# Two transformer blocks in float32 on one core: seven products of halves in the first feed-forward too, modulation sums on GpSimd, rotary tables made early

## The chip, the cores and the metric

The kernel runs on one core of one Trainium2 chip. The metric is the device time of one execution in microseconds. The engines are named as the profile names them: PE is TensorE's matmul, PEld its weight load, DVE is VectorE, ACT is ScalarE, POOL is GpSimd, SP is SyncE. SBUF is the on-chip memory, PSUM the buffer that matmuls add up in.

## What is computed

1024 tokens of width 1024 go through two blocks, all in float32. The reference, cut to what matters here:

```python
def hybrid_layer(x, ...):                       # first block
    ...                                         # mixer: dilated attention beside a gated unit
    h = rms_norm(x, g_pre_ffn)
    f = jnp.square(jax.nn.relu(h @ w_ff1)) @ w_ff2      # 1024 -> 4096 -> 1024
    return x + rms_norm(f, g_post_ffn)

def second_block(x, c, positions, w_ada, ...):
    mod = silu(c) @ w_ada + b_ada               # 6 x 1024 modulation values: shifts, scales, gates
    sh1, sc1, gt1, sh2, sc2, gt2 = split(mod, 6)
    h = _rmsnorm(x, g_mix) * (1 + sc1) + sh1
    q, k, v, qi, ki, wi, cu = split(h @ w_in)
    q, k, qi, ki = _partial_rope(..., positions)        # cos and sin of positions * inv_freq
    ...                                         # sparse attention, convolution, output projection
    h = _rmsnorm(x, g_mlp) * (1 + sc2) + sh2
    u = jnp.square(jax.nn.relu(h @ w_up))
    x = x + gt2 * (u @ w_down)
```

## The kernel before

Activations lie feature by feature: a tile is 128 features x 1024 tokens, a half is 512 tokens. Each float32 product is three matmuls of rounded parts: high weight x high operand, high x low, low x high. ACT makes a high part by a copy into the rounded type, DVE makes the low part by subtracting it. A weight slab (128 x 1024) comes by DMA from SP into one of two buffers `raw`.

**First feed-forward** (`ffn(FFN1, 0, ...)`, loops over four groups). A group is eight products up (`XH`, `XL` against `whi`, `wlo`, `product`, L1505) and eight products down (`UH`, `UL`). Each product has 48 matmuls of 512 columns. DVE scales and rectifies the tile of an up product (L2359), ACT squares it and makes `UH`, DVE makes `UL`. The down result is added to `XT` by DVE (L2379).

Beside it runs the modulation `mod = silu(c) @ w_ada`, 48 chunks of 128 columns: POOL loads a chunk (`ada_load`, L819), multiplies it by `silc` (L830), DVE sums its eight slices (`tensor_reduce`, L2344) into `RED`, and PE sums over partitions with one column of ones (`ada_sum`, L1774). The order on DVE and PE is fixed: one such sum behind each up product and behind every second down product.

**Second feed-forward** (`FF_UNITS`, L137 and on). Here the product down is taken with seven products of halves (Strassen-Winograd) where the usual way takes eight. The hidden width is cut into 8 parts of four tiles. An up tile is four units of 12 matmuls (`up_unit`, L2006). A part has four pairs of output tiles; each pair has seven units `(pair, q)` of six matmuls (`pair_unit`, L2025). The order of units is written out: in a part, `up(next, 0..2)`, `(0,0)`, `up(next, 3)`, then for each pair p: q = 1, 2, 3, 4, then q = 0 of pair p+1 (for the last pair one up unit), then 5, 6; then the rest of three up tiles.

- Four of the seven weights are sums of quarters of the slab, made by POOL (`weight_sums`, L931, L934, L936), the others are quarters as loaded.
- The weights' parts live in a ring of `RING` = 10 places (`RH`, `RL`). The weights for unit r are made when unit r-10 is done: ACT copies (`unit_high`, L1430), DVE subtracts (`unit_low`, L2704).
- The bank of each finished pair unit is added to `XT` by DVE (`read_bank`, L2716). In DVE's program unit i's `read_bank` stands first, and then the `unit_low` for which unit i made room. PE waits for reads: unit q = 4 of a pair for the read of its q = 1, q = 1 for that of q = 0, q = 5 for q = 3, q = 6 for q = 4.
- Operands of the seven products are sums of the squared tile's halves, split into `UOH` (ACT) and `UOL` (DVE) in `operand_high` and `operand_low` (L2728, L2733, L2740, L2745), written out at fixed units in `TILES_AT`.

**Between the two blocks** comes the norm of the feed-forward (its sums of squares on PE, L1548; statistics back through DVE and ACT; the scale spread over PSUM by PE, L1571), the residual, another norm and the input projection `IN2`. PE is kept busy by idle matmuls (`fill`, L1538). The rotary angles are computed by DVE beside the last group (`angles`, 128 x 1024), cosine and sine by ACT before `IN2` (L1237), and DVE's `rope` uses `COS` and `SIN` behind each product of `IN2`.

Of the kernel before, what the change touches and what calls it, by code (L numbers as in the profile page):

```python
# [14 lines left out]
F32 = mybir.dt.float32  # L15
# [8 lines left out]
P = 128  # L24
# [5 lines left out]
DH = 64  # L30
# [102 lines left out]
RING = 10  # L133
# [45 lines left out]
FF_SLAB_AT = {slab: at for at, slab in enumerate(FF_SLABS)}  # L179
LAST_OF_SLAB = [max(at for at, unit in enumerate(RING_UNITS) if unit[:2] == slab) for slab in FF_SLABS]  # L180
# [18 lines left out]
def build(nc, slabs, ada, xT, vecs, lnrow, sgu_wT, rel_bias, positions, consts, hot, outT, dbg=None):  # L199
# [69 lines left out]
    UH = at("UH", [P, KT_N, S], A_R, F32R)  # L269
    UL = at("UL", [P, KT_N, S], A_R + 32768, F32R)  # L270
    RELU = at("RELU", [P, S], A_R + 65536)
    USQ = at("USQ", [P, S], A_R + 65536 + 4096)
    RBS = at("RBS", [P, S], A_R + 65536 + 4096)
    ADA = [at(f"ADA{b}", [P, KT_N, P], A_R + 65536 + 8192 + 4096 * b) for b in range(2)]
    RED = [at(f"RED{b}", [P, P], A_R + 65536 + 16384 + 512 * b) for b in range(2)]
# [4 lines left out]
    RL = at("RL", [P, RING, UNIT_COLS], A_R + 69632, F32R)  # L280
    RH = at("RH", [P, RING, UNIT_COLS], A_WHI + 4096, F32R)
    WSUM = [at(f"WSUM{b}", [P, 4, UNIT_COLS], at_b) for b, at_b in enumerate((A_WHI, A_R + 79872))]
    assert A_R + 79872 + 4096 <= nc.sbuf_usable_end and A_WHI + 14336 <= A_XT
# [64 lines left out]
    tab_spill = nc.dram_tensor("tab_spill", [HEADS * N_TABLE], F32, kind="Internal").ap()  # L348
    tiled = lambda t: t.rearrange("(k p) t -> p k t", p=P)
# [62 lines left out]
    first_scaled = sem("first_scaled")  # L412
# [7 lines left out]
    usq_ready, u_hi, u_split = sem("usq_ready"), sem("u_hi"), sem("u_split")  # L420
    ada_loaded = [sem(f"ada_loaded{b}") for b in range(2)]
    ada_prod, ada_red, mod_col, mod_ready = sem("ada_prod"), sem("ada_red"), sem("mod_col"), sem("mod_ready")
    silc_ready = sem("silc_ready")
    pos_loaded, angle_ready, rope_ready = sem("pos_loaded"), sem("angle_ready"), sem("rope_ready")
# [188 lines left out]
    def _(sp):  # L613
# [47 lines left out]
        load_pairs(0, first_loop)  # L661
# [33 lines left out]
    def _(pool):  # L695
# [242 lines left out]
        for pair in range(PAIRS):  # L938
            weight_sums(pair)
# [1901 lines left out]
```

## Time and profile before

| | us |
|---|---|
| median of 3 runs | 2700.1 |
| lowest, highest | 2698.31, 2714.0 |
| the profiled execution | 2707.75 |
| its span, from first to last instruction | 2705.9 |
| PE busy | 2585.9 (96%) |
| DVE, ACT, POOL busy | 1539.8 (57%), 979.8 (36%), 421.6 (16%) |
| mean granted clock of PE | 0.974 |

The profiled execution lies 7.65 us over the median. Matmuls overlap in the records (a matmul of 512 columns shows some 390 ns, and the next one starts some 227 ns after it), so time per matmul is taken from the start of one to the start of the next. The granted clock is a share of full speed: 1.0 is 2.4 GHz, 0.5 is 1.2 GHz.

### The profile page before, as it was taken

What the parts mean: (1) busy time and instruction counts of PE and PEld (TensorE: products, weight loads), DVE (VectorE), ACT (ScalarE), POOL (GpSimd) and SP (SyncE); (2) the same over time, 40 slices, a digit from 0 to 9 for tenths busy, and PEclk for the clock granted to TensorE, in tenths of its full rate; (3) what the DMA queues carried; (4) which work ended last, traced back from release to release, by engine and by line L of the source; (5) the groups of instructions that cost most, each with busy time, mean ns of one, the idle gap of its engine ahead of it and who ended that gap; (6) DMA issues with size and microseconds to landing.
All of it is one profiled execution on the core that took longest, in us unless ns stands there. A gap on an engine that the chain in (4) does not pass through costs nothing.

```text
span 2705.9 us, 29849 instructions
## 1 busy us (share of the span) xinstructions
PE 2585.9 (96%) x11258; PEld 2058.4 (76%) x11258; DVE 1539.8 (57%) x2107; ACT 979.8 (36%) x1460; POOL 421.6 (16%) x393
## 2 busy tenths in 40 slices
PE   7999999989999999999998998899999999999985
PEld 5888677877888888888874786665778888888874
DVE  5242676365334243345657988775456666666655
ACT  4111466233112021122225586545334444334431
POOL 0000454002112121121000311110001111111111
PEclk9999799999999999999899999999999999999997
DMA  4111111233223222232310111000211111111111
GB/s 167 47 47 43 36 62 35 78 112 122 74 82 96 76 86 86 78 96 68 148 36 8 36 55 39 6 8 20 101 39 53 42 54 48 63 55 47 47 46 63
DMA packets 54355, 169.51 MB, mean 63 GB/s; under 512 B 7527, under 2 KB 11111, under 8 KB 54183
## 3 DMA queue, kind: packets, MB, share of 16 engines
q1 hardware_dynamic: 36496, 103.75, 12.0%
q0 software_dynamic: 17728, 63.98, 7.0%
q8 instruction: 87, 1.43, 0.2%
q14 instruction: 44, 0.36, 0.0%
HBM read 151.52 MB, written 12.68 MB: 61 GB/s over the span
## 4 chain that ended last, share of the span: by engine, by line
PE 83%; DVE 8%; ACT 4%; issue 4%; DMA 0%; SPq 0%; DVEq 0%; POOL 0%; ACTq 0%; POOLq 0%
PE G L1505 38%; PE G L2006 13%; PE TP L2025 11%; PE G L1525 4%; PE TP L1936 2%; ACT TK L1281 2%; PE G L1854 1%; PE G L1706 1%; PE TP L1727 1%; PE TP L1677 1%; PE G L1870 1%; PE TP L1548 1%; PE TP L1571 1%; ACT T L1267 1%; PE TP L1732 1%
## 5 line engine op out<-in xcount | busy, mean ns | idle before, releaser
L1505 PE MATMUL G<-XH,whi 128*128 128x512 f32 x1232 | 389.3, 397 | 1.9 <-ACT T L1267 1.1
L1505 PE MATMUL G<-XL,whi 128*128 128x512 f32 x1232 | 380.8, 390 | 0.0
L1505 PE MATMUL G<-XH,wlo 128*128 128x512 f32 x1232 | 380.4, 390 | 0.0
L962 ACT ACTIVATE whi<-raw 128x1024 fp32r<-128x1024 f32 x119 | 125.3, 1053 | 417.4 <-PE G L1505 378.4
L1505 PEld LDWEIGHTS G<-XH,wlo 128*128 128x128 f32 x1232 | 231.9, 188 | 49.0
L1505 PEld LDWEIGHTS G<-XL,whi 128*128 128x128 f32 x1232 | 231.8, 188 | 49.0
L1505 PEld LDWEIGHTS G<-XH,whi 128*128 128x128 f32 x1232 | 228.8, 189 | 52.7 <-issue 6.0
L2716 DVE SCALAR_TENSOR_TENSOR XT<-TP,mod,XT 128x512 f32<-128x512 f32 x224 | 167.8, 750 | 56.7 <-PE TP L2025 56.7
L2065 DVE TENSOR_TENSOR wlo<-raw,whi 128x1024 fp32r<-128x1024 f32 x107 | 130.9, 1224 | 114.1 <-ACT whi L962 113.8
L2025 PE MATMUL TP<-UOH,RH 128*128 128x512 f32 x448 | 175.3, 391 | 6.8 <-issue 6.8
L2025 PE MATMUL TP<-UOL,RH 128*128 128x512 f32 x448 | 175.0, 391 | 0.0
L2025 PE MATMUL TP<-UOH,RL 128*128 128x512 f32 x448 | 175.0, 391 | 0.0
L2704 DVE TENSOR_TENSOR RL<-raw,RH 128x256 fp32r<-128x256 f32 x216 | 96.6, 450 | 129.7 <-ACT RH L1430 129.7
L2006 PE MATMUL G<-XH,RH 128*128 128x512 f32 x512 | 158.0, 390 | 3.3 <-DVE XL L2114 3.3
L1505 PE MATMUL G<-UH,whi 128*128 128x512 f32 x512 | 159.2, 392 | 0.0
L1505 PE MATMUL G<-UL,whi 128*128 128x512 f32 x512 | 157.7, 389 | 0.0
L2006 PE MATMUL G<-XL,RH 128*128 128x512 f32 x512 | 157.7, 389 | 0.0
L1505 PE MATMUL G<-UH,wlo 128*128 128x512 f32 x512 | 157.7, 389 | 0.0
L2006 PE MATMUL G<-XH,RL 128*128 128x512 f32 x512 | 157.6, 389 | 0.0
L1430 ACT ACTIVATE RH<-raw 128x256 fp32r<-128x256 f32 x216 | 89.0, 415 | 186.7 <-PE TP L2025 119.2
L931 POOL TENSOR_TENSOR WSUM<-raw 128x512 f32<-128x512 f32 x32 | 42.6, 1331 | 638.5 <-DMA raw<-slabs 622.0
L1205 ACT ACTIVATE RELU<-RELU 128x1024 f32<-128x1024 f32 x32 | 34.0, 1062 | 243.0 <-DVE RELU L2359 225.1
(340 smaller groups left out, 4708.6 us busy)
## 6 DMA issues: line engine op xcount, KB each, us to landing
raw<-slabs SPq DMA_DIRECT2D x183, 512.0 KB, 3.5
ADA<-ada POOLq DMA_DIRECT2D x48, 512.0 KB, 3.8
x_spill<-XT POOLq DMA_DIRECT2D x2, 4096.0 KB, 14.3
BIAS<-tab_spill POOLq DMA_DIRECT2D x8, 960.0 KB, 5.0
XT<-xT SPq DMA_DIRECT2D x8, 512.0 KB, 9.1
XRE<-xT POOLq DMA_DIRECT2D x8, 512.0 KB, 3.8
XRE<-x_spill POOLq DMA_DIRECT2D x8, 512.0 KB, 3.7
XT<-x_spill POOLq DMA_DIRECT2D x1, 4096.0 KB, 14.5
```

Source lines behind the costliest of these rows:

```text
L931: pool.tensor_tensor(out[:, 0:2, :], quarter[:, 2, :].unsqueeze(1).broadcast_to([P, 2, UNIT_COLS]), quarter[:, 0:4:3, :], ALU.subtract).th ...
L962: act.activation(whi[b][:, :, :].rearrange("p k n -> p (k n)"), raw[b][:, :], ACT.Copy).then_inc(hi_ready, 1)
L1281: t_counted.inc(act.activation((TK1, TK2)[t_counted.n % 2][:, 0:w], SC[:, score_at(TOPK_TILE + n):score_at(TOPK_TILE + n + 1)], ACT.Sign, ...
L1430: act.activation(RH[:, r % RING, :], unit_source(unit), ACT.Copy).then_inc(unit_hi, 1)
L1505: last = pe.matmul(G[b][:, half, :], w[b][:, k, :], x[:, k, half * HALF:(half + 1) * HALF], start=(at_k == 0 and n == 0), stop=(at_k == KT ...
L1525: last = pe.matmul(G[b][:, half, :], w[b][:, k, :], x[:, k, half * HALF:(half + 1) * HALF], start=(at_k == 0 and n == 0), stop=(at_k == KT ...
L1936: pe.matmul(TP[1][:, u % 2, :], VO2[r][:, c, :], PT2[n % 4][:, :], start=(c == 0), stop=(c == i)).then_inc(p2_used, 1)
L2006: last = pe.matmul(G[b][:, half, :], w[:, j * P:(j + 1) * P], x[:, k, half * HALF:(half + 1) * HALF], start=(k == 0 and at_n == 0), stop=( ...
L2025: last = pe.matmul(bank_of(pair, q), w[:, sub * P:(sub + 1) * P], x[:, op, sub, :], start=(q in (0, 2, 3) and sub == 0 and at_n == 0), sto ...
L2065: dve.tensor_tensor(wlo[b][:, :, :].rearrange("p k n -> p (k n)"), raw[b][:, :], whi[b][:, :, :].bitcast(F32).rearrange("p k n -> p (k n)" ...
L2704: dve.tensor_tensor(RL[:, r % RING, :], unit_source(unit), RH[:, r % RING, :].bitcast(F32), ALU.subtract).then_inc(unit_lo, 1)
L2716: dve.scalar_tensor_tensor(out=out, in0=bank_of(pair, q), scalar=mod[:, 40 + m:41 + m], in1=out, op0=ALU.mult, op1=ALU.add).then_inc(bank_ ...
```

## The change

1. The first feed-forward uses the units of the second: `ffn(w)` in every engine's program takes w = 0 or 1. Its matmuls down go from 8 to 7 for each pair of tiles and part. For w = 0 the tile is scaled by DVE (`tile_scaled`). The first four tiles of w = 0 are only rectified at first, and scaled, squared and split behind `up(3,0)` to `up(4,1)`, once the norm's scale is there.
2. The ring has 8 places in place of 10, in both feed-forwards. `weight_sums` is four subtractions of 256 columns (before: one of 512, two of 256). Two of them overwrite quarters of the slab; the last one waits for the low part of unit q = 2. The third now has to be there for q = 1 (`SUM_BY`).
3. The modulation's sums move from DVE to POOL, in half chunks (`ada_chunk`), and stand in POOL's program between the weight sums: one chunk behind each of the first three pairs of a part, the rest of seven behind the fourth. The first load waits until the operands of part 0 are made. PE takes the columns behind up tiles 1, 2 and 3 of each later part.
4. The rotary angles are made on 128 x 64 in the first block's input projection, go to DRAM, and are fetched by POOL into `COS` and `SIN` before `IN2`.
5. At the end of the first feed-forward the sums of squares are those of the second (two tiles for each pair).

```diff
-RING = 10
+RING = 8
-    SUM_OF = {1: 2, 3: 0, 4: 1, 6: 3}
-    SUM_BY = {1: 2, 3: 1, 4: 1, 6: 3}
-    RAW_OF = {0: 0, 2: 1, 5: 3}
+    SUM_OF = {1: 1, 4: 0}
+    SUM_BY = {1: 3, 3: 2, 4: 1, 6: 4}
+    RAW_OF = {0: 0, 2: 1, 3: 2, 5: 3, 6: 1}
...
+ADA_SUMS = {(k, j): n for k in range(1, FF_PARTS) for j, n in ((1, 2 if k == FF_PARTS - 1 else 3), (2, 2), (3, 2))}
...
+    for unit, stages in (((3, 0), ((0, -1), (0, 0), (1, -1), (0, 1))), ((3, 1), ((1, 0), (0, 2), (2, -1), (1, 1))),
+                         ((3, 2), ((1, 2), (2, 0), (2, 1))), ((3, 3), ((3, -1), (2, 2), (3, 0))),
+                         ((4, 0), ((3, 1),)), ((4, 1), ((3, 2),))):
+        TILES_AT[0].setdefault(UNIT_AT[(UP,) + unit], []).extend(stages)
...
+        def weight_sums(w, pair):                       # POOL
+            ...
+            pool.tensor_tensor(out[:, 0, :], quarter[:, 2, :], quarter[:, 3, :], ALU.subtract).then_inc(sums_made, 1)
+            pool.wait_ge(sums_made, made + 1)
+            pool.tensor_tensor(quarter[:, 2, :], quarter[:, 2, :], quarter[:, 0, :], ALU.subtract).then_inc(sums_made, 1)
+            pool.wait_ge(sums_made, made + 2)
+            pool.tensor_tensor(out[:, 1, :], quarter[:, 3, :], quarter[:, 2, :], ALU.subtract).then_inc(sums_made, 1)
+            pool.wait_ge(sums_made, made + 3)
+            pool.wait_ge(unit_lo, w * N_PREPARED + RING_AT[(PAIR, pair, 2)] + 1 - FIRST_PREPARED)
+            pool.tensor_tensor(quarter[:, 1, :], quarter[:, 1, :], out[:, 1, :], ALU.subtract).then_inc(sums_made, 1)
+        def ada_chunk(a):                               # POOL
+            for b in range(2):
+                half = ADA[:, b, :, :]
+                ...
+                pool.tensor_tensor(half, half, silc[:, b * KT_N // 2:(b + 1) * KT_N // 2].unsqueeze(2).broadcast_to([P, KT_N // 2, P]),
+                                   ALU.mult).then_inc(ada_step, 1)
+                ...
+                pool.tensor_tensor(half[:, 0:2, :], half[:, 0:2, :], half[:, 2:4, :], ALU.add).then_inc(ada_step, 1)
+                ...
+                if b == 0:
+                    pool.tensor_tensor(RED[a % 4][:, :], half[:, 0, :], half[:, 1, :], ALU.add).then_inc(red_made, 1)
+                else:
+                    pool.tensor_tensor(RED[a % 4][:, :], RED[a % 4][:, :], half[:, 0, :], ALU.add).then_inc(red_made, 1)
+                    pool.tensor_tensor(RED[a % 4][:, :], RED[a % 4][:, :], half[:, 1, :], ALU.add).then_inc(red_made, 1)
+                if a + 1 < ADA_N:
+                    ada_load(a + 1, b)
-        ada_load(0, 0)
-        ada_load(1, 1)
-        with pool.Fori(0, 22) as t:
-            ...
+        for pair in range(PAIRS):
+            weight_sums(0, pair)
+            if pair == 0:
+                pool.wait_ge(op_lo, LOWS_OF_PART)
+                ada_load(0, 0)
+                ada_load(0, 1)
+            part, last = pair // FF_TILES, pair % FF_TILES == FF_TILES - 1
+            due = ADA_FIRST.get((part + 2, 1), ADA_N) if part < FF_PARTS - 1 else ADA_N
+            for _ in range(due - chunk if last else min(1, due - chunk)):
+                ada_chunk(chunk)
+                chunk += 1
...
+            for at_u in range(first, N_UNITS):          # DVE, ffn(w)
+                kind, n, v = FF_UNITS[at_u]
+                if kind == PAIR:
+                    read_bank(w, n, v)
+                for r in PREPARE_AT.get(at_u, ()):
+                    unit_low(w, r)
+                for n_tile, stage in TILES_AT[w].get(at_u, ()):
+                    operand_low(w, n_tile, stage)
...
-        act.wait_ge(angle_ready, 2)
-        for tab, angle in zip((COS, SIN), ANG):
-            act.activation(tab[:, :], angle[:, :], ACT.Sin).then_inc(rope_ready, 1)
-        act.wait_ge(rope_ready, 2)
+        for tab, rest in ((COS, 1.0), (SIN, 0.0)):      # POOL, behind the write of x_spill
+            pool.memset(tab[:, :], rest).then_inc(rot_filled, 1)
+        ...
+        for n, tab in enumerate((COS, SIN)):
+            for first in (0, ROT_ROWS, DH, DH + ROT_ROWS):
+                pool.dma_start(tab[first:first + ROT_ROWS, :], rot_spill[n]).then_inc(rot_loaded, 16)
```

## Rows read from the trace of the kernel before

**Rows 1.** The page: engine busy time, and the chain by line.

```profile
PE 2585.9 (96%) x11258; PEld 2058.4 (76%) x11258; DVE 1539.8 (57%) x2107; ACT 979.8 (36%) x1460; POOL 421.6 (16%) x393
PE G L1505 38%; PE G L2006 13%; PE TP L2025 11%; PE G L1525 4%; PE TP L1936 2%; ACT TK L1281 2%; PE G L1854 1%; PE G L1706 1%; PE TP L1727 1%; PE TP L1677 1%; PE G L1870 1%; PE TP L1548 1%; PE TP L1571 1%; ACT T L1267 1%; PE TP L1732 1%
```

**Rows 2.** Chain in time order (start, length, what): two feed-forwards and the norm between.

```profile
598.72 8.45 PE G L1525 x36
...
772.35 11.01 PE G L1505 x48
...
949.42 11.17 PE G L1505 x48
...
1303.66 1.79 PE TP L1548 x16
...
1377.90 1.72 PE TP L1824 x4
...
2141.16 34.00 PE TP L2025 x150
...
2222.76 34.00 PE TP L2025 x150
```

**Rows 3.** Groups by line: shapes, count, busy, mean ns of one, idle before.

```profile
L1505 PE MATMUL G<-UH,whi 128*128 128x512 f32 x512 | 159.2, 392 | 0.0
L2025 PE MATMUL TP<-UOH,RH 128*128 128x512 f32 x448 | 175.3, 391 | 6.8 <-issue 6.8
L2728 DVE TENSOR_TENSOR UOL<-TILE,UOH 128x512 fp32r<-128x512 f32 (+1 forms) x80 | 78.6, 1000 | 0.0
L2359 DVE SCALAR_TENSOR_TENSOR RELU<-G,RBS 128x1024 f32<-128x1024 f32 x28 | 34.3, 1224 | 95.5 <-PE G L1505 95.5
```

**Rows 4.** The same view, POOL alone, with the DMA issues of the modulation.

```profile
L830 POOL TENSOR_TENSOR ADA<-ADA,silc 128x1024 f32<-128x1024 f32 x44 | 84.1, 1912 | 14.5 <-DMA ADA<-ada 13.8
L931 POOL TENSOR_TENSOR WSUM<-raw 128x512 f32<-128x512 f32 x32 | 42.6, 1331 | 638.5 <-DMA raw<-slabs 622.0 <-DVE RL L2704 16.6
L819 POOL DMA_DIRECT2D ADA<-ada x48 | 28.0, 584 | 525.6 <-DVE RED L2344 524.0 <-DVE XL L2288 1.6
```

**Rows 5.** DMA issues: KB each, median us from issue to landing.

```profile
ADA<-ada POOLq DMA_DIRECT2D x48, 512.0 KB, 3.8
x_spill<-XT POOLq DMA_DIRECT2D x2, 4096.0 KB, 14.3
```

**Rows 6.** Timeline of DVE between pair units, second feed-forward.

```profile
2149.36 0.75 DVE L2716 SCALAR_TENSOR_TENSOR XT<-TP,mod,XT 128x512 f32<-128x512 f32 x1 [0.28 <-PE TP L2025]
2150.03 0.41 DVE L2704 TENSOR_TENSOR RL<-raw,RH 128x256 fp32r<-128x256 f32 x1
```

**Rows 7.** Timelines of POOL and of DVE where both work at once.

```profile
2120.98 1.29 POOL L931 TENSOR_TENSOR WSUM<-raw 128x512 f32<-128x512 f32 x1 [10.91 <-DMA raw<-slabs]
2123.23 1.07 POOL L936 TENSOR_TENSOR WSUM<-raw,WSUM 128x256 f32<-128x256 f32 x1
2121.51 1.05 DVE L2704 TENSOR_TENSOR RL<-raw,RH 128x256 fp32r<-128x256 f32 x1 [2.55 <-ACT RH L1430]
...
2142.87 0.74 POOL L936 TENSOR_TENSOR WSUM<-raw,WSUM 128x256 f32<-128x256 f32 x1
```

**Rows 8.** PE's waits in 600:665 and 2600:2706: us in total, times, longest.

```profile
PE TP L1774 <- DVE RED L2344: 2.4, 1, 2.4
...
PE TP L2025 <- issue: 6.8, 1, 6.8
PE TP L1548 <- DVE SSQF L2075: 4.6, 1, 4.6
```

**Rows 9.** Stretches after such waits: us, PE, PEld, DVE, ACT, POOL busy, clock, DMA.

```profile
659.00:662.00 3.00, 2.80 (x7) 2.25 (x8) 0.72 (x2) 2.11 (x2) 2.07 (x2) 0.50 0.54 193
2627.00:2630.00 3.00, 3.00 (x8) 2.32 (x8) 0.56 (x2) 0.37 (x1) 0.00 (x0) 0.50 0.00 0
```

**Rows 10.** Timeline of ACT before IN2.

```profile
1346.38 1.04 ACT L1237 ACTIVATE SIN<-ANG 128x1024 f32<-128x1024 f32 x1
```

More of the change, by code:

```diff
@@ L847, in _ @@
+        assert chunk == ADA_N
         pool.wait_ge(spilled, 16)
@@ L1802, in _, with unit_parts, up_unit @@
-        ffn(FFN1, 0, 16)
+        def unit_parts(w, unit, xh, xl):
+            at_r = RING_AT[unit] % RING
+            return ((RH[w][:, at_r, :], xh), (RH[w][:, at_r, :], xl), (RL[:, at_r, :], xh))
+        def up_unit(w, n, v):
+            base = FF_BASE[w]
+            b, r = (base + n) % 2, RING_AT[(UP, n, v)]
+            if n < 2 and v == 0:
+                pe.wait_ge(lo_ready, base + n + 1)
+                pe.wait_ge(psum_free[b], (base + n) // 2 + 1)
+            elif n >= 2:
+                pe.wait_ge(unit_lo, w * N_PREPARED + r + 1 - FIRST_PREPARED)
+                if v == 0 and w == 0 and n - 2 >= SCALED_LATE:
+                    pe.wait_ge(scaled, n - 1)
+                elif v == 0:
+                    pe.wait_ge(relued, SCALED_LATE * w + n - 1)
+            for j in range(2):
+                k = 2 * v + j
+                if n == 0:
+                    pe.wait_ge(x_split, FF_SPLITS[w] + k + 1)
+                for at_n, (wt, x) in enumerate(unit_parts(w, (UP, n, v), XH, XL)):
+                    for half in range(2):
+                        last = pe.matmul(G[b][:, half, :], wt[:, j * P:(j + 1) * P], x[:, k, half * HALF:(half + 1) * HALF],
+                                         start=(k == 0 and at_n == 0), stop=(k == KT_N - 1 and at_n == 2))
+            last.then_inc(unit_done, 1)
@@ new lines, in ada_sums, with ffn @@
+        def ada_sums(part, j):
+            pe.wait_ge(bank_read, EVICTED_BY[(FF_TILES * part - 1, 5)])
+            first = ADA_FIRST[(part, j)]
+            for a in range(first, first + ADA_SUMS[(part, j)]):
+                pe.wait_ge(red_made, 3 * a + 3)
+                pe.matmul(TP[1][:, 1, a:a + 1], RED[a % 4][:, :], ones[:, 0:1], start=True, stop=True,
+                          skip_group_check=True).then_inc(col_made, 1)
+        def ffn(w):
+            for kind, n, v in FF_UNITS:
+                if kind == PAIR:
+                    pair_unit(w, n, v)
+                    continue
+                up_unit(w, n, v)
+                if w == 0 and (n, v) == (2, 2):
+                    norm_stat(KT_N, SSQ)
+                if w == 0 and (n, v) == (2, 3):
+                    norm_spread()
+                if w == 0 and v == 3 and divmod(n, FF_TILES) in ADA_SUMS:
+                    ada_sums(*divmod(n, FF_TILES))
@@ L2751, in _ @@
[L2751 to L2762 removed]
+        ffn(1)
```

735 lines of the change are left out of this document (328 added, 407 removed).

## The prediction

> **What bounds the kernel now.** I read the page first. PE is busy 96% of the span, and the three largest lines of the chain are its matmuls [rows 1]. So I asked the chain in time order for the two feed-forwards and for what lies between them [rows 2]. The reader is to see one matmul line behind another. The first feed-forward, from 598.72 to 1303.66, takes 704.9 us. One part of the second, from pair unit to pair unit, takes 2222.76 - 2141.16 = 81.60 us for 192 matmuls up and 168 down, 0.2267 us each: PE waits for nothing there. Then I looked at what PE waits for at the two openings and ends [rows 8], and, because the change moves work to POOL, at POOL's and DVE's own rows [rows 4, 6, 7].
>
> **Products removed.** The matmuls down are counted in three lines of equal count: 512 in the first feed-forward, 448 in the second [rows 3]. The change takes away 3 x 64 = 192 matmuls: 192 x 0.2267 = **-43.5 us**.
>
> **Opening and columns.** Of the old 704.9 us, 3012 matmuls (the 60 that ran before 598.72 left out of 3072) take 682.8. The other 22.1 are: 48 column sums, by a group's 949.42 - 772.35 = 177.07 us less 768 x 0.2267 = 174.1, so 3.0 for 12 and 11.9 in all [rows 2]; about 5 of stall where the first four tiles are scaled (a wait of 2.4 us on `RED`, then PE at clock 0.5 [rows 8, 9]); and about 5 for the norm's statistics and spread. Columns taken two and three at a time should save 3; the spread behind `up(2,3)` hides its wait of about 1.6; the old stall goes: **-9.6 us**.
>
> The new opening has its own stall. `(0,1)` of part 0 needs nine low parts of operands, and DVE begins with them only after the scale and `up(3,0)`. From the start of `up(3,0)` PE has eight up units and one pair unit, 8 x 2.72 + 1.36 = 23.1 us. DVE has in that time four scalings of 1.22, nine lows at a mean of 1.0 [rows 3], six sums of like sizes (6), ten `RL` at 0.41 [rows 6], and begins 3 us late: 27.0 us, and about one of waits on ACT: 27.8. Stall 4.7, and 1.8 for the clock, which fell to 0.5 for over 3 us behind both waits of this size [rows 8, 9]: **+6.5 us** (bounds: 0 if the work packs perfectly, 10).
>
> **End.** The last part's operands stand directly before their use. The second feed-forward shows this as PE's wait of 6.8 us, with PE at 0.5 behind it: +8.6. At its end PE waits 4.6 us for the squares of two tiles [rows 8, 9]; before, the first one began its columns at once: +5. Together **+13.6 us** (bounds 8 and 18).
>
> **Ring of 8 in the second feed-forward.** DVE shows 0.28 us of idle per pair unit of 1.36 [rows 6]; preparing 8 units ahead leaves 7 x 1.36 = 9.5 us for 1.1 us of work. 0 (bounds 0 and 4). **Rotary tables:** cosine and sine ended at 1347.4 [rows 10], before PE's spread did, and the angles lay beside products: taking both away gives 0. POOL's eight fetches stand behind the 4 MB write of 14.3 us [rows 5] that begins near 1338: some 1360, and the first `rope` is due at 1377.9 [rows 2]. 0; if this cover went, some us at `rope`. The angles on 64 columns in the first projection are 15 small operations beside products of 10.9 us: 0 (bounds 0 and 3).
>
> **Modulation on POOL: the term that decides.** A chunk is two products of 512 columns, two sums of 256 and three of 128, with seven gaps of about 0.08 between them and two DMA issues of 0.584 [rows 4]. POOL took 0.74 us for 256 columns [rows 7], 1.33 for 512 and 1.91 for a product of 1024 [rows 4]: about 0.18 fixed and 2.2 ns a column for a sum. So 1.05, 0.74, 0.46: 2 x 1.05 + 2 x 0.74 + 3 x 0.46 + 0.56 + 1.17 = 6.7 us. Alone, that is. Beside DVE it is longer: DVE's `RL` took 1.05 in place of 0.41 where POOL's 2120.98 ran, and POOL's own 256 columns 1.07 in place of 0.74 beside DVE [rows 6, 7]. Five `RL` fall into a chunk, each holding it up some 0.2: 7.7 us (bounds 6.7 and 8.7).
>
> The Trainium skill, "SBUF — State Buffer", "Who interferes with whom", says that a VectorE instruction with two SBUF inputs and a GpSimd instruction that reads SBUF exclude each other for the whole instruction. The rows agree; by it a chunk is 7.7 and the forecast stands, without it 6.7 and the sum below would be 23 us lower. Its "Perfetto Trace Analysis", "Optimizing Scalar/DVE Operations", adds that moving work between these two may not help.
>
> Now the queue. POOL's order is: sums 1 to 3 of pair p+1 only after chunk p, and chunk p only after sum 4 of pair p, which waits for the low part of `(p,2)`. `(p+1,1)` needs sum 3. If that is late, ACT's copy stands still, and DVE's `unit_low` stands still in front of the next `read_bank`. PE goes three units on, and stops at the unit that needs that read. So PE has 2 us of grace, not 8 units.
>
> A middle part, t = 0 at the start of `(0,1)`. Pair 0's chunk runs before t = 0, in the up units, and costs nothing. `(1,2)` is prepared behind `(0,1)`: low part at 2.45; sum 4 at 3.4; chunk to 11.1; three sums (0.74 + 0.08 each, and 0.2 for DVE) 13.75; copy and low part of `(2,1)` 14.65; the read 15.3. PE needs it at 10 x 1.36 = 13.6: 1.7 late. From there one round is 0.4 + 0.85 + 7.7 + 2.65 + 0.9 + 0.7 = 13.2 us, while PE's is 7 x 1.36 = 9.5: 3.7 late for pair 3. The four chunks behind pair 3 fall into 43.5 us of up units: nothing. So 5.4, and half the time 1.8 for the clock: 6.3 for each of parts 1 to 6, 38 us. Part 7 has no chunks.
>
> In part 0 the loads wait for the last operand, 0.6 after `(0,1)` starts: issue and landing 3.8 [rows 5], chunk to 12.0, sums 14.65, read 16.25, needed at 4.1: 12.2, clock 1.8, and two rounds more (1.9 and 3.7): 20 us. **+58 us** for all parts. Bounds: with 6.7 a chunk 3.0 per part and 17 in part 0, 35 us; with 8.7, 9 and 25, 80 us. A gain is excluded here: DVE's sums cost PE nothing before but the 2.4 us counted above. I take the middle, as the rows with both engines at work are those that this stage will have.
>
> **Sum.** -43.5 - 9.6 + 6.5 + 13.6 + 58 = +25.0 us. On the profiled 2707.75 that is 2732.8; it lies 7.65 over the median of the runs, and on 2700.1 it gives **2725 us**.
>
> **Rivals.**
> - *POOL keeps up.* The products gain and nothing waits for sums: 2700.1 - 33 = 2667 us. For it: POOL was 16% busy, and 48 chunks and 32 weight sums are 48 x 7.7 + 32 x 3.5 = 480 us of some 670. Against it: the order puts a whole chunk between a pair's sums and the next pair's, and the average doesn't help there. It decides if a chunk takes under 4 us.
> - *Only part 0 waits, and chunks are near 6 us.* 17 + 6 x 2 = 29 us: 2696 us.
> - *DVE becomes the bound of the pair stage.* Its 1.08 us of 1.36 per unit [rows 6] leave 0.28, and a wait of 0.3 to 0.6 behind each POOL operation eats it. 0.1 us over in 18 of 28 units of 7 parts is 13 us, and with chunks of 8.7 (+22) 2760 us. For it: the rows with both engines. Against it: a unit's read has 2 us of grace.
> - *The change doesn't do what it says,* a transfer being late: the slabs' loads are the same in number and go by SP, so this I hold for unlikely.
>
> **Chances.** Forecast (2707 to 2745) 0.47; only part 0 and short chunks (2676 to 2707) 0.25; POOL keeps up (below 2676) 0.13; DVE bound (above 2745) 0.15. Leaving out most of the two outer cases, the range is 2673 to 2755; the likeliest case alone is 2707 to 2745. A measurement of this kernel can tell about 1% from no change, 2673 to 2727. Of the forecast's 38 us, 20 lie within 1%: half of its 0.47. Faster by over 1%: 0.13. Within 1%: 0.25 + 0.24 = 0.49. Slower: 0.23 + 0.15 = 0.38.
>
> **What will show it.** `UH` and `UL` gone, 448 of 512 matmuls left, 0.2267 us each where PE runs: the first step. A stall of 4 to 7 us before `(0,1)` of part 0, and one of about 7 at tile 31: the opening and the end. In the pair stages of parts 1 to 6, PE waiting at q = 4 of pairs 1 and 2 for DVE's read, DVE for ACT's copy, ACT for POOL's sum: the queue. A mean of POOL's groups over 0.9 for 256 columns and `RL` over 0.5: the shared port. If the pair stages show no such wait, or a chunk is under 5 us, the forecast is wrong and the time is that of the first rival. If the stalls are there but at the up units, the queue is right and its place wrong.

## The result: slower by 3%, and the profile after

| | us |
|---|---|
| median of 3 runs, after | 2783.93 (2779.36 to 2792.56) |
| median before | 2700.1 |
| ratio, 95% interval | 1.030 (1.027 to 1.033) |
| the profiled execution, after | 2779.36, span 2777.6 |

The forecast was 2725, with a range of 2673 to 2755. The time lies 59 us over the forecast and 29 over the range. From the page of the kernel after, engine busy time and the chain by line, beside [rows 1]:

```profile
PE 2567.2 (92%) x11066; PEld 2035.7 (73%) x11066; DVE 1741.0 (63%) x2635; ACT 1071.3 (39%) x1789; POOL 763.2 (27%) x916
...
PE TP L1860 18%; PE G L1838 17%; PE G L1549 13%; PE G L1569 3%; POOL ADA L885 2%; PE TP L2022 2%; ACT TK L1390 2%; POOL ADA L888 2%; PE G L1751 1%; PE G L1940 1%; DVE UOL L2405 1%; PE TP L1772 1%; PE TP L1722 1%; PE G L1956 1%; PE TP L1593 1%
```

PE has 192 matmuls fewer, as the change says, and yet the span grew by 71.7 us: PE's idle time grew by 90. (The medians differ by 83.8; the profiled execution before lies over its median, the one after 4.6 us under.) POOL's lines (L885 and L888, the modulation's products and sums) are now in the chain that ends last, with POOL at only 27% of the span. In the second feed-forward nothing moved. The chain in time order shows the part of [rows 2] again, 2217.40 - 2135.80 = 81.60 us:

```profile
2135.80 34.00 PE TP L1860 x150
...
2217.40 34.00 PE TP L1860 x150
```

So the loss lies in the first feed-forward. What PE waited for there, 590:1375 (us in total, times, longest), beside [rows 8]:

```profile
PE TP L1860 <- DVE XT L2379: 61.5, 18, 7.1
PE TP L1860 <- DVE XT L2377: 17.5, 4, 7.4
PE TP L1860 <- issue: 7.2, 1, 7.2
PE TP L1860 <- DVE RL L2362: 3.4, 1, 3.4
PE G L1838 <- DVE RL L2362: 1.9, 1, 1.9
```

PE waits for DVE's `read_bank` (L2377 in part 0, L2379 later). Three places of one middle part, from PE's timeline (start, length, what, then in brackets the idle time before it and what ended it):

```profile
871.87 0.47 PE L1860 MATMUL TP<-UOH,RH 128*128 128x512 f32 x1 [0.28 <-DVE XT L2379]
...
884.51 0.76 PE L1860 MATMUL TP<-UOH,RH 128*128 128x512 f32 x1 [2.85 <-DVE XT L2379]
...
952.90 0.77 PE L1860 MATMUL TP<-UOH,RH 128*128 128x512 f32 x1 [6.55 <-DVE XT L2379]
```

The first two are units q = 4 of the part's second and third pair: the queue that was forecast, in its place. The third, the largest, is unit `(0,1)` of the next part, and no step of the forecast has it. The part as a whole, 855.6 to 952.9 (columns as in [rows 9]):

```profile
855.60:952.90 97.30, 87.61 (x374) 71.46 (x375) 63.12 (x94) 28.78 (x58) 61.40 (x79) 0.94 0.26 82
```

97.3 us against 81.6 of matmuls: 9.7 of waits; some 3.7 where, behind the longer waits, matmuls start 0.43 us apart in place of 0.227 (granted clock 0.50, the lower of the two, from 856 to 859 and from 885 to 887: ten matmuls behind the wait of 6.6 and six behind that of 2.85); and 1.6 for the seven columns with what they upset.

What stands behind the wait of 6.55? From POOL's timeline of that part, the last rows of one chunk and the sums behind:

```profile
894.21 0.81 POOL L888 TENSOR_TENSOR ADA<-ADA 128x256 f32<-128x256 f32 x1
910.91 0.45 POOL L893 TENSOR_TENSOR RED<-ADA 128x128 f32<-128x128 f32 x1 [15.89 <-PE TP L1871]
...
933.92 0.75 POOL L866 TENSOR_TENSOR WSUM<-raw 128x256 f32<-128x256 f32 x1
...
935.57 0.74 POOL L870 TENSOR_TENSOR WSUM<-raw 128x256 f32<-128x256 f32 x1
```

`RED` has four places. The fifth chunk of the part waits 15.89 us until PE takes columns behind up tile 1 (L1871) and so empties the first place. The rest of it and two more chunks then run in a row, and only at 933.92 does POOL begin the sums for the next part's first pair. ACT and DVE stand behind them:

```profile
936.40 0.42 ACT L1256 ACTIVATE RH<-WSUM 128x256 fp32r<-128x256 f32 x1 [4.37 <-POOL WSUM L870]
...
936.85 0.42 DVE L2362 TENSOR_TENSOR RL<-WSUM,RH 128x256 fp32r<-128x256 f32 x1 [5.49 <-ACT RH L1256]
...
938.47 1.22 DVE L2392 SCALAR_TENSOR_TENSOR TILE<-G,RBS 128x1024 f32<-128x1024 f32 x1
...
952.08 0.68 DVE L2379 SCALAR_TENSOR_TENSOR XT<-TP,XT 128x512 f32<-128x512 f32 x1
```

DVE waits 5.49 us for a weight that is due eight units later, and in its program the scaling of the part's last tile stands behind that. The operands end late, and so does the read of `(0,0)` that PE needs for `(0,1)`.

### The profile page after: what moved, and what is told of

It is laid out like the page before. It is cut to its first block, busy times and chain, and to the rows that moved or that the text cites. A ratio compares the mean times of both kernels' runs of the same rounds, so it can differ in the third digit from the quotient of the medians.

```text
span 2777.6 us, 31068 instructions
## 1 busy us (share of the span) xinstructions
PE 2567.2 (92%) x11066; PEld 2035.7 (73%) x11066; DVE 1741.0 (63%) x2635; ACT 1071.3 (39%) x1789; POOL 763.2 (27%) x916
## 4 chain that ended last, share of the span: by engine, by line
PE 67%; DVE 11%; POOL 8%; issue 7%; ACT 5%; DMA 1%; SPq 0%; DVEq 0%; POOLq 0%; ACTq 0%
PE TP L1860 18%; PE G L1838 17%; PE G L1549 13%; PE G L1569 3%; POOL ADA L885 2%; PE TP L2022 2%; ACT TK L1390 2%; POOL ADA L888 2%; PE G L1751 1%; PE G L1940 1%; DVE UOL L2405 1%; PE TP L1772 1%; PE TP L1722 1%; PE G L1956 1%; PE TP L1593 1%
## 5 line engine op out<-in xcount | busy, mean ns | idle before, releaser
L1860 PE MATMUL TP<-UOH,RH 128*128 128x512 f32 x896 | 363.5, 406 | 96.3 <-DVE XT L2379 61.5
L2362 DVE TENSOR_TENSOR RL<-raw,RH 128x256 fp32r<-128x256 f32 x560 | 281.4, 507 | 218.9 <-ACT RH L1256 218.4
L1860 PE MATMUL TP<-UOL,RH 128*128 128x512 f32 x896 | 359.6, 401 | 0.0
L1860 PE MATMUL TP<-UOH,RL 128*128 128x512 f32 x896 | 358.7, 400 | 0.0
L1838 PE MATMUL G<-XH,RH 128*128 128x512 f32 x1024 | 319.2, 393 | 13.9 <-DVE XL L2347 8.8
L1860 PEld LDWEIGHTS TP<-UOH,RH 128*128 128x128 f32 x896 | 175.2, 196 | 143.5 <-DVE RL L2362 82.5
L1838 PEld LDWEIGHTS G<-XH,RH 128*128 128x128 f32 x1024 | 190.1, 188 | 55.8 <-DVE XL L2347 9.1
L1838 PEld LDWEIGHTS G<-XH,RL 128*128 128x128 f32 x1024 | 192.8, 188 | 40.7
L1838 PEld LDWEIGHTS G<-XL,RH 128*128 128x128 f32 x1024 | 192.5, 188 | 40.7
L1860 PEld LDWEIGHTS TP<-UOH,RL 128*128 128x128 f32 x896 | 174.7, 195 | 38.0
L1860 PEld LDWEIGHTS TP<-UOL,RH 128*128 128x128 f32 x896 | 175.5, 196 | 36.4
L2379 DVE SCALAR_TENSOR_TENSOR XT<-TP,mod,XT 128x512 f32<-128x512 f32 x224 | 167.7, 749 | 52.6 <-PE TP L1860 51.0
L2379 DVE SCALAR_TENSOR_TENSOR XT<-TP,XT 128x512 f32<-128x512 f32 x208 | 142.5, 685 | 40.2 <-PE TP L1860 39.2
```

What stands on the lines that cost most here:

```text
L1838: last = pe.matmul(G[b][:, half, :], wt[:, j * P:(j + 1) * P], x[:, k, half * HALF:(half + 1) * HALF], start=(k == 0 and at_n == 0), stop= ...
L1860: last = pe.matmul(bank_of(pair, q), wt[:, sub * P:(sub + 1) * P], x[:, op, sub, :], start=(q in (0, 2, 3) and sub == 0 and at_n == 0), st ...
L2362: dve.tensor_tensor(RL[:, r % RING, :], unit_source(w, RING_UNITS[r]), RH[w][:, r % RING, :].bitcast(F32), ALU.subtract).then_inc(unit_lo, 1)
L2379: dve.scalar_tensor_tensor(out=out, in0=bank_of(pair, q), scalar=mod[:, 40 + m:41 + m] if w else 1.0, in1=out, op0=ALU.mult, op1=ALU.add). ...
```

## The experiments

For comparison between kernels I use, beside the medians, one stretch of each profiled execution: from the end of the spread of the scale ahead of the first feed-forward (before: 568.50 + 2.07 = 570.57) to the point from which the products of `IN2` run without a wait (before: 1358.53). What lies outside of it differs by several us between executions of one and the same code: from 276 to 290 and from 290 to 300 us the granted clock was 1.00 and 0.66 in the kernel after, 0.61 and 0.50 in e13, whose program is the same up to there. Within the stretch, the last piece, from PE's wait at tile 31 to `IN2`, has the same code in the kernel after and in all of its variants and takes 101.0 to 102.7 us in them. So a difference of under some 2 us between two stretches, one execution each, tells nothing.

| kernel | median | ratio to before (95%) | stretch |
|---|---|---|---|
| before | 2700 to 2705 | | 787.96 |
| after | 2783.93 | 1.030 (1.027 to 1.033) | 872.22 |
| e1 five `RED` | 2744.78 | 1.014 (1.007 to 1.021) | 832.42 |
| e2 sums first | 2736.24 | 1.011 (1.004 to 1.018) | 821.53 |
| e3 both | 2688.15 | 0.994 (0.991 to 0.997) | 775.27 |
| e4 after, no modulation | 2675.96 | 0.989 (0.982 to 0.996) | 757.47 |
| e5 e3 + statistics early | 2690.05 | 0.995 (0.993 to 0.997) | 774.71 |
| e6 e3 + longer chunks | 2705.3 | 1.000 (0.998 to 1.002) | 791.48 |
| e7 before, no modulation | 2685.93 | 0.993 (0.991 to 0.996) | 768.56 |
| e8 three `RED` | 2841.32 (one run) | | 925.32 |
| e9 e5 + stages early | 2684.77 | 0.993 (0.991 to 0.996) | 771.08 |
| e10 e9 + lows among squares | 2675.65 | 0.990 (0.986 to 0.994) | 767.74 |
| e11 after + columns early | 2760.74 | 1.023 (1.018 to 1.028) | 849.90 |
| e12 e10 + columns early | 2679.61 | 0.992 (0.989 to 0.995) | 773.26 |
| e13 e11, chunk moved | 2736.9 | 1.012 (1.006 to 1.018) | 825.48 |

**e1: five places for the column sums.**

```diff
-                    if a >= 4:
-                        pool.wait_ge(col_made, a - 3)
-                    pool.tensor_tensor(RED[a % 4][:, :], ...
+                    if a >= 5:
+                        pool.wait_ge(col_made, a - 4)
+                    pool.tensor_tensor(RED[a % 5][:, :], ...
```

> One edit to the changed kernel: the column sums' buffers RED are five instead of four, so a chunk waits for the columns of the fifth chunk before it and not of the fourth. Theory A (the ring of RED holds POOL up): the fifth chunk of each part no longer stands for 15.9 us until PE takes the columns behind up tile 1; POOL ends its chunks some 8 us earlier, so the sums of the next part's first pair are there about 925 instead of 933.9 (part 855 to 953), and the wait of 6.6 us at the unit (0,1) of parts 1 to 6 falls under 1 us, with its 2.3 us at the lower clock: 6 x 8.9 = 53 us less, about 2726 us profiled, while the waits of about 1 and 2.9 us inside the pair stage stay. Theory B (the wait at (0,1) comes from the shared access of DVE and POOL to SBUF, the chunks slow DVE's operands): the work on both engines is the same, so the wait stays near 6 us and the time near 2775. Theory C (only the queue of the forecast, chunk in front of sums): no more than 5 us less.

The stretch fell by 39.8 us. The wait at `(0,1)` of parts 1 to 6 fell from 6.6 to between 1.0 and 1.2; inside the pair stage the wait at the second pair grew from about 1 to between 2.2 and 2.5, and the one at the third stayed at 2.9 in three parts and fell to between 1.4 and 1.6 in three. Gone with the ring is also the wait of 3.4 us for a low part at the start of part 7, the fourth of PE's waits above. Theory A holds, with three quarters of its size. The wait of POOL for PE's columns, summed over all chunks, goes with the number of places; the group of the first sum, L893 or its like, in the kernels with three, four and five (columns as in [rows 3]):

```profile
L893 POOL TENSOR_TENSOR RED<-ADA 128x128 f32<-128x128 f32 x48 | 27.4, 570 | 163.2 <-PE TP L1871 160.0
```

```profile
L893 POOL TENSOR_TENSOR RED<-ADA 128x128 f32<-128x128 f32 x48 | 27.4, 571 | 109.8 <-PE TP L1871 106.6
```

```profile
L894 POOL TENSOR_TENSOR RED<-ADA 128x128 f32<-128x128 f32 x48 | 27.6, 575 | 53.8 <-PE TP L1872 50.6
```

**e8: three places.** As e1, with `a % 3` and `a - 2`.

> The changed kernel with three buffers RED in place of four, nothing else. Theory A (the ring sets the wait at the unit (0,1) of parts 1 to 6: 1 us with five, 6.6 with four): the fourth chunk too stands until PE takes columns behind up tile 1, POOL ends one chunk of 7.5 us later, the wait becomes about 14 us and the time 2779 + 6 x 7.5 = 2824. Theory B (the wait at (0,1) is a matter of the last chunk's place alone): 2780.

53 us more in the stretch, 62 in the one time. The size is a little over theory A's, the place is another: the wait at `(0,1)` is 7.1, where it was 6.6 to 7.1. PE now waits for POOL as well, where it takes the columns (3.1 to 3.5 us behind up tile 2 and, in five parts of six, 1.4 to 2.9 behind tile 3), and the wait of 3.4 us at part 7 is 9.8. The ring couples both ways.

**e2: the sums in front of the chunk.**

```diff
             weight_sums(0, pair, first=pair % FF_TILES == 0)     # sum 4 alone for the other pairs
+            if not last:
+                weight_sums(0, pair + 1, last=False)             # sums 1 to 3 of the next pair
             for _ in range(due - chunk if last else min(1, due - chunk)):
                 ada_chunk(chunk)
```

> One edit to the changed kernel: in POOL's order the first three weight sums of a part's second, third and fourth pair stand in front of the chunk of the pair before, not behind it; the fourth sum stays behind the chunk. Ring of RED as in the changed kernel (four). Theory A (two separate causes, ring and queue): the waits inside the pair stage (1 and 2.9 us with about 1.5 at the lower clock, 5 us a part) go and those at (0,1) stay or grow by what POOL's later chunks cost; in part 0 the waits of 7.4, 1.9 and 1.5 us go. 6 x 5 + 11 = 41 us less, about 2738 profiled; if the pair stage's time is only handed on to the wait at (0,1), it is some 11 us less, 2768. Theory B (DVE is the bound of the pair stage): the waits stay, 2775 or more.

50.7 us less in the stretch: theory A, and 10 us more than it says. No wait over 0.6 us is left inside a pair stage of parts 1 to 6; part 0's three waits are gone. The ones at `(0,1)` are 5.1 to 5.6, 8.6 us less in all, where theory A has them stay or grow. So of the 51 us some 42 are the forecast's queue in its place; it said 58.

**e3: both.**

> Both edits in one kernel: five buffers RED, and the first three sums in front of the chunk. Theory A (ring and queue together are the whole price of the modulation on POOL): parts 1 to 6 fall from 97.3 to about 84 us (81.6 of matmuls, 1.6 of columns, about 1 of rest), part 0 loses some 11 us: 2779 - 80 - 11 = 2688 profiled, a little under the kernel before. Theory B (POOL has not the time: 7 chunks of 7.5 and 4 pairs of sums of 3.3 are 66 us of 81.6, and it must wait for DVE, PE and loads between): a wait of several us stays at (0,1) or in the pairs, about 2720. Theory C (shared access makes DVE the bound): over 2740.

96.95 us less in the stretch, 6 more than the two alone add up to (put on top of the other, the ring is worth 46 and the order 57), and at 0.994 (0.991 to 0.997) the kernel is now a little faster than before, by under 1%. A middle part lasts 961.0 - 877.0 = 84 us (one window, columns as in [rows 9]):

```profile
877.00:961.00 84.00, 83.59 (x377) 69.08 (x375) 63.71 (x93) 29.27 (x59) 60.89 (x79) 1.00 0.29 95
```

POOL does the same 61 us of work in that part as in the changed kernel, and DVE the same 63 to 64. Neither amount was the cause; the order and the ring were.

**e4: the changed kernel without the modulation.** No loads and chunks on POOL, no columns on PE; `mod` is the bias.

> The changed kernel with the modulation left out: no loads and chunks on POOL, no columns on PE, and DVE copies the bias alone into mod, so the modulation is that of the bias only. All else is as in the changed kernel (seven products, ring of 8, rotary tables fetched). The forecast put this at 2700.1 - 33 = 2667 for the median and 2675 profiled, since it counted every loss of the modulation's place as waits for POOL. Theory A (POOL's chunks and what waits for them are all of the loss in parts 1 to 6): part pitch 81.6 as in the second feed-forward, no wait at (0,1) but in part 0; 2779 - 6 x 15.7 - 13 = 2672 profiled. Theory B (ring of 8, four small sums, or the scaling by DVE cost something by themselves): parts stay at 84 us or more and the time is 2690 or more.

```profile
PE TP L1850 <- DVE XT L2365: 7.6, 1, 7.6
PE TP L1850 <- issue: 7.5, 1, 7.5
PE TP L1583 <- DVE SSQF L2101: 4.6, 1, 4.6
```

These are PE's longest waits of 560:1400 but for the norm ahead: none lies in parts 1 to 6, whose pitch is 81.6. One of them, with PE busy throughout (columns as in [rows 9]):

```profile
877.00:958.60 81.60, 81.60 (x362) 67.57 (x361) 54.30 (x94) 29.27 (x58) 13.27 (x16) 1.00 0.15 52
```

Theory A: the modulation's place costs 872.22 - 757.47 = 114.8 us of the stretch, and the ring of 8, the four small sums and DVE's scaling cost those parts nothing.

**e7: the kernel before without the modulation.** The same left out there.

> The kernel before with the modulation left out: no loads and products on POOL, no sums on DVE, no columns on PE, and DVE copies the bias alone into mod, so the modulation is that of the bias only. The forecast counted its price before at 11.9 us of columns and 5 us of stall where the first tiles are scaled. Theory A: 17 us less than the kernel before; against it the changed kernel without the modulation then gains only some 10 us and not the 25 that the forecast's terms give without columns (products -43.5, opening stall +6.5, end +13.6, spread -1.6), because opening and end cost about 11 us more than forecast. Theory B (DVE's sums or POOL's products delayed more before than was seen): 25 us less or more. Theory C: under 10 us less.

19.4 us less in the stretch and 17.4 in the median: theory A. Against it the rest of the change gains 768.56 - 757.47 = 11.1 us, not 25.

**e6: longer chunks in e3.**

```diff
+                    for again in range(2):
+                        pool.tensor_tensor(RED[a % 5][:, :], half[:, 0, :], half[:, 1, :], ALU.add)...
```

> Both edits of the earlier kernel, and each chunk on POOL lengthened by two repeats of its first sum of 128 columns (same operands, same result): about 1.2 us a chunk, 8.4 us a part. Theory A (with the sums in front and five RED POOL has slack, 14 us of waiting in a part of 84): the part stays at 84 us and the time within 3 us of the kernel without the repeats. Theory B (POOL's amount of work counts, as the forecast priced it at about 3 us a part for 1 us of chunk): 1.2 x 3 x 6 = 22 us more. Theory C (more POOL work slows DVE through the shared access until DVE is the bound; DVE is busy 64 of 84 us): 1 us a part, 6 us more.

16.2 us more, nearest to theory B, and my theory A falls: the 14 us of POOL's waiting in a part were not slack. The wait at `(0,1)` rose from 0.4 to between 1.6 and 2.7 in parts 2 to 6 and from 2.2 to 2.6 in part 1; parts 1 to 5 each last 1.9 to 2.9 us longer, and part 0 3.9, which makes the 16. In the up stage four chunks stand in one row in front of the sums that are due. The 4.7 us that POOL waited within that row are gone, used up by about 4 x 1.2; I take it that the slower DVE beside it is the rest. The other 9.7 us, spent waiting for the low parts that free a slab, lie behind those sums: in the part looked at they shrank to 6.7, and PE's wait grew all the same.

**e11: the columns earlier.**

```diff
-                if w == 0 and v == 3 and divmod(n, FF_TILES) in ADA_SUMS:
+                if w == 0 and v == (1 if n % FF_TILES == 1 else 3) and divmod(n, FF_TILES) in ADA_SUMS:
```

> The changed kernel with one edit: PE takes the first columns of each later part behind unit (1,1) of up tile 1 and not behind (1,3), two up units or 5.4 us earlier. The buffers stay four, the order on POOL stays. Theory A (POOL's fifth chunk waits for these columns, and everything behind it up to the sums of the next part's first pair comes later by that wait): the wait of 6.6 us at (0,1) falls by 5.4 to about 1.2, and its stretch at the lower clock goes with it: 6 x 7.5 = 45 us less, 2739. Theory B (the wait at (0,1) depends on the amount of POOL's work or on the shared access of DVE and POOL): under 10 us less, 2775 or more.

22.3 us less in the stretch: half of theory A. The wait at `(0,1)` fell from 6.6 to 3.4, not to 1.2. The sums were there in time (DVE scales tile 3 at 929.83, 1.1 us after its product), so the rest needs another cause. DVE from that scaling on:

```profile
929.83 1.22 DVE L2392 SCALAR_TENSOR_TENSOR TILE<-G,RBS 128x1024 f32<-128x1024 f32 x1
...
933.58 1.53 DVE L2362 TENSOR_TENSOR RL<-WSUM,RH 128x256 fp32r<-128x256 f32 x1 [2.45 <-ACT RH L1256]
935.04 1.75 DVE L2419 TENSOR_TENSOR TILE<-TILE,TILE 128x1024 f32<-128x1024 f32 x1
936.72 1.48 DVE L2405 TENSOR_TENSOR UOL<-TILE,UOH 128x1024 fp32r<-128x1024 f32 x1
...
940.37 2.89 DVE L2405 TENSOR_TENSOR UOL<-TILE,UOH 128x1024 fp32r<-128x1024 f32 x2
...
943.52 0.68 DVE L2379 SCALAR_TENSOR_TENSOR XT<-TP,XT 128x512 f32<-128x512 f32 x1
```

**e13: no chunk beside these operands.**

```diff
-            for _ in range(due - chunk if last else min(1, due - chunk)):
+            for _ in range(due - chunk if last else min(1, due - chunk) if part == 0 or pair % FF_TILES else 0):
```

> The changed kernel with the first columns behind (1,1), and one edit more: in parts 1 to 6 the chunk behind the first pair stands with those behind the fourth (0, 1, 1 and 5 chunks behind the four pairs, before 1, 1, 1 and 4). With the columns early the sums were there in time and tile 3 of a part was scaled 1.1 us after its product, yet a wait of 3.4 us stayed at (0,1): the chain from that scaling to the read of (0,0) took 13.4 us while PE has 12.2, and POOL ran the first pair's chunk beside it (low parts of 256 columns 1.46 to 1.53 us, in place of 0.41). Theory A (shared access of DVE and POOL stretches that chain): without the chunk there the chain takes about 10.5 us and the wait at (0,1) falls under 0.7, while the sums are as late as before; with the queue's wait of 0.4 to 1.1 us at the second pair and the lower clock behind both, 6 x 5.5 = 33 us less, about 2728 for the median. Theory B (the chain is DVE's and ACT's own order of work, 13 us with or without POOL): the wait stays at 3.4 and at most the queue's share of the second pair goes, 6 us less. Theory C (one chunk more behind the fourth pair makes the sums late again): the wait rises towards 6.6.

The same instructions of DVE, one part of this kernel:

```profile
927.38 1.22 DVE L2392 SCALAR_TENSOR_TENSOR TILE<-G,RBS 128x1024 f32<-128x1024 f32 x1
...
931.13 0.43 DVE L2362 TENSOR_TENSOR RL<-WSUM,RH 128x256 fp32r<-128x256 f32 x1 [2.45 <-ACT RH L1256]
931.47 1.22 DVE L2419 TENSOR_TENSOR TILE<-TILE,TILE 128x1024 f32<-128x1024 f32 x1
932.60 1.22 DVE L2405 TENSOR_TENSOR UOL<-TILE,UOH 128x1024 fp32r<-128x1024 f32 x1
...
934.80 1.82 DVE L2405 TENSOR_TENSOR UOL<-TILE,UOH 128x1024 fp32r<-128x1024 f32 x2
...
936.88 0.68 DVE L2379 SCALAR_TENSOR_TENSOR XT<-TP,XT 128x512 f32<-128x512 f32 x1
```

From scaling to read it is 9.5 us in place of 13.7, and the wait at `(0,1)` is gone (under 0.4). Theory A: that rest was POOL and DVE at SBUF together. The gain is 24.4 us and not 33, since the queue's waits at the second and third pair came out at 2.8 and, in five parts of six, 1.4 to 2.9.

**e5: the norm's statistics earlier, in e3.** `norm_stat` behind `(2,0)` and `norm_spread` behind `(2,1)`.

> Both edits of the earlier kernel (five RED, sums first), and one more: PE takes the column sums of the norm's squares behind up unit (2,0) and the spread of the scale behind (2,1), two up units (5.4 us) earlier than behind (2,2) and (2,3). DVE stands still for 9.5 us before the statistics there, and its work from the copy of the scale to the read of (0,0) is 28.9 us without a larger gap (626.67 to 655.59), so: Theory A (the opening's wait is DVE's work counted from the spread): the wait of 6.64 us at (0,1) of part 0 falls to about 1.2 and the stretch at the lower clock behind it goes: 7 us less, about 2681 for the median. Theory B (it is counted from the end of tile 3's product or from ACT): the wait stays at 6 and the time at 2688.

Theory A falls: the wait stayed 6.64, and the time did not move (0.995 of the kernel before; e3 0.994). DVE has the scale at 614.65 and uses it at 623.64:

```profile
614.65 1.23 DVE L2451 COPY RBS<-TP 128x1024 f32<-128x1024 f32 x1 [2.53 <-PE TP L1621]
...
623.30 0.43 DVE L2367 TENSOR_TENSOR RL<-raw,RH 128x256 fp32r<-128x256 f32 x1 [2.29 <-ACT RH L1261]
623.64 2.35 DVE L2392 TENSOR_TENSOR TILE<-TILE,RBS 128x1024 f32<-128x1024 f32 x2
```

In the written order the scaling stands behind a low part that ACT can begin only when PE is done with an earlier unit.

**e9: the stages earlier too.** In `TILES_AT[0]` the stages listed for `(3,0)`, `(3,1)` and `(3,2)` move to `(2,2)`, `(2,3)` and `(3,0)`.

> The kernel with five RED, sums first and the norm's statistics two units earlier, where the wait of 6.64 us at (0,1) of part 0 had stayed: there DVE and ACT stood in their written order behind the parts of weights that units (2,3) and (3,0) give room for, and scaled the first tile only at 623.64, 9 us after the scale was there. The one edit: the stages of the first three tiles are written two units earlier, behind up units (2,2), (2,3) and (3,0). Theory A (the written order binds the opening): tile 3 is scaled when its unit (3,3) ends, near 631 instead of 639.5, its operands take 10 us more, and the wait at (0,1) falls under 1.5 us with its stretch at the lower clock: 7 to 8 us less than without the edit, 2681 for the median. Theory B (DVE has not the time: 29 us of work between the scale and the read of (0,0)): the wait stays above 4 us.

The wait fell from 6.64 to 2.19, two thirds of it; the lower clock behind it stayed (ten matmuls, 2.5 us, where it was 2.8). 3.6 us less in the stretch, against 7 to 8: the cause is theory A's, its size half. Tile 3 is scaled at 643.46 (this stretch begins 8.35 us later than e5's, so that is 4.4 us earlier), not when its unit ends, some 4 us before, since DVE still has the lows of tile 2 to make.

**e10: low parts among the squares.** `unit_low` for the six units of `(2,0)` to `(3,1)` stands between DVE's sums of squares.

> The kernel of the stages two units earlier, and DVE makes the low parts for up(2,0) to (3,1) among the sums of squares and not behind them; the statistics stand behind (2,1), the spread behind (2,2). Theory A (the wait of 1.9 us at up(2,0) is DVE's order alone): that wait and the 1.6 us at the lower clock behind it go, nothing else moves: 3.5 us less than the kernel without the edit. Theory B (the statistics come later by the six low parts, 2.2 us, and the opening's wait grows by that): within 1 us of it.

3.3 us less in the stretch. The wait of 1.9 us at `(2,0)` is gone, as theory A has it, and the wait at `(0,1)` went back up from 2.2 to 3.6, as theory B has it: up to there 2.3 us are gained. Another 1.5 lie in the last piece, whose code is the same, so the size is not shown. Of the kernels with the modulation this one has the lowest median: 2675.65, ratio 0.990 (0.986 to 0.994); the interval of e12 overlaps it.

**e12: all edits.**

> All edits together: five RED, sums first, the opening's statistics, stages and low parts earlier, and the first columns of a part behind (1,1). Theory A: the waits left at (0,1) of parts 1 to 6 (4.5 us in all) go too; against five RED and sums first alone (2688) it is 8 + 3.5 + 4 = 15 us less, 2673, about 1% under the kernel before, and within 3 us of the changed kernel without any modulation less its opening (2676 - 11) plus ten us of columns (2675). Theory B (the gains at the opening are handed on to part 0's pairs, where the first chunk waits for its load): 2681.

5.5 us more in the stretch than e10: neither theory. The waits at `(0,1)` of parts 1 to 6 were 8.3 us in all, against 4.2 without the early columns; 1.3 of the rest lie in the last piece, whose code is the same. I take it that with five places POOL's chunks move to other instructions of DVE's; no run here shows it.

## Why the prediction was wrong, step by step

Read in the stretch, the forecast was -25.0 without the modulation, +66.9 for the modulation on POOL (58 and 8.9 of columns), and -16.9 for what it cost before: +25. Measured are -11.1 (e7 to e4), +114.8 (e4 to after) and -19.4 (e7 to before): +84.3.

1. **Products removed, ring of 8, rotary tables: right.** 192 matmuls went, 0.2267 us each where PE runs (81.60 for 360). The second feed-forward did not move. The eight fetches of the tables were issued from 1417.33 on and took 9.2 to 9.4 us in the median; no wait of DVE's for them shows, and `IN2` runs without a wait from 1436.72.
2. **Opening and end: right in kind, short by 13.9 us.** In e4 and e7, from which the 13.9 comes: the wait at `(0,1)` of part 0 was 7.6 (6.64 in the kernel after) and the clock behind it some 2.3, where I had 4.7 and 1.8: 3.4 more. I had worked from DVE's amount of work; e5 and e9 show that for two thirds of the wait it is the written order, behind low parts that wait for PE's units. I had put the wait of 1.9 us at `(2,0)` with 1.7 at the lower clock at nothing: 3.6 for low parts behind sums of squares (e10). Tile 31 cost 7.5 and 2.2 behind it for 8.6 forecast [rows 8], 1.1 more, and from PE's last unit to `IN2` it is 61.0 us where it was 53.5: +7.5 for +5. That makes about 10.6 of the 13.9; the rest I can't place.
3. **The queue in the pair stage: right, and slightly too dear.** A chunk in a pair stage took 7.4 us (860.40 to 867.78), 7.7 forecast; beside the operands, in the up stage, one took 9.9 (916.53 to 926.46). The waits were at most 1.1 and 2.85 for 1.7 and 3.7 in a middle part, and 7.4, 1.9 and 1.5 for 12.2, 1.9 and 3.7 in part 0, in the units named. Putting the sums first takes away 50.7 us, some 42 of them here; forecast 58.
4. **The step that failed: "The four chunks behind pair 3 fall into 43.5 us of up units: nothing", and with it "Pair 0's chunk runs before t = 0, in the up units, and costs nothing".** I compared 4 x 7.7 us with 43.5 and did not ask what each chunk waits for. The diff shown has `RED[a % 4]`; the order of PE has the columns behind up tile 1, 15.9 us after the fifth chunk could have gone on. From there the rest of that chunk, two more, the sums and DVE's program hang on one another. By e1 the ring alone is 39.8 us, and 46 once the sums stand first (e2 to e3). And the first pair's chunk, although POOL had time for it, lies beside the operands that PE waits for next, and stretches them by 4 us a part (e11 to e13).

Of the signs, the stalls at `(0,1)` of part 0 and at tile 31 and the waits at q = 4 came as named. The shared port came by half: `RL` took 0.58 us and more in the mean (over 0.5), POOL's 256 columns 0.75 to 0.89 (under 0.9). The last sign, stalls at the up units, comes closest to what happened: `(0,1)` stands right behind them.

The rivals: POOL keeps up at 2667 is what e3 comes near to with the order and the ring mended; its stretch lies 20 us above that rival's, 13.9 of them opening and end. That only part 0 waits is refuted by the 2.85 us in each of parts 1 to 6. DVE as the bound of the pair stage did not come about: it is busy 64 us of 84 in e3 without holding PE up there.

The Trainium skill, "SBUF — State Buffer", "Who interferes with whom", on which the forecast drew, says also that a VectorE instruction with at most one SBUF input, outside of the 2-port modes, doesn't contend with GpSimd. The rows agree. DVE's low parts, reads and scalings by form in parts 1 to 6, first of the kernel after and then of e4, where POOL has only its weight sums (columns as in [rows 3]):

```profile
L2362 DVE TENSOR_TENSOR RL<-raw,RH 128x256 fp32r<-128x256 f32 x211 | 122.0, 582 | 71.2 <-ACT RH L1256 71.2
L2379 DVE SCALAR_TENSOR_TENSOR XT<-TP,XT 128x512 f32<-128x512 f32 x168 | 115.1, 685 | 31.1 <-PE TP L1860 30.3
L2392 DVE SCALAR_TENSOR_TENSOR TILE<-G,RBS 128x1024 f32<-128x1024 f32 x23 | 27.9, 1212 | 0.0
```

```profile
L2350 DVE TENSOR_TENSOR RL<-raw,RH 128x256 fp32r<-128x256 f32 x244 | 108.8, 448 | 103.1 <-ACT RH L1246 103.1
L2367 DVE SCALAR_TENSOR_TENSOR XT<-TP,XT 128x512 f32<-128x512 f32 x178 | 122.6, 689 | 46.0 <-PE TP L1850 46.0
L2380 DVE SCALAR_TENSOR_TENSOR TILE<-G,RBS 128x1024 f32<-128x1024 f32 x26 | 31.6, 1216 | 0.0
```

The low part, with two operands in SBUF, takes 582 ns in the mean where it takes 448 without the chunks; the read and the scaling, with one in SBUF and one in PSUM, take 685 and 1212 where they take 689 and 1216.

## What to carry to other kernels

When work moves to an idle engine, write down for each of its steps what it waits for and who empties the buffer it fills, and count as slack only the waiting that lies in front of the result that is due: here POOL was 27% busy and its work on the modulation cost 114.8 us of the stretch, 97 of which one more buffer and another order gave back. A transfer of work between two engines that share an access is to be placed by what the other engine does in the same microseconds, not by the sum of their loads.

## What was not expected of the hardware

- An instruction of DVE with two operands in SBUF was held up by about a whole instruction of POOL: in e11 a low part of 128x256 took 1.53 us beside a product of POOL's of 1.05, 0.43 in e13 without; two of 128x1024 took 2.89 in place of 1.82. POOL lost as well: its sums of 128 columns there took 1.32 us in place of 0.46.
- The same small matmuls of the first block's attention ran at a granted clock of 0.61 and 0.50 (276 to 290 and 290 to 300) in the profile of e13 and 1.00 and 0.66 in that of the kernel after, with nothing changed before them; the stretch behind begins 6.4 us later in e13. The cause is open.
